# Retention: v and gate of each head by seven quarter-block products instead of eight, with x and y out of SBUF

### What is the reference?

```python
def retention_mixer(h, w_in, w_out):       # 4 heads, dk 256, dv 512, chunks of 128
    proj = h @ w_in                        # (512 x 1024) @ (1024 x 6144)
    q, k, v, gate = split(proj)            # per head 256, 256, 512, 512 columns
    q = rotary(q, pos); k = rotary(k, pos) * dk ** -0.5
    # over chunks: (q k^T * decay) v, plus q (decayed state of the earlier chunks)
    y = rms_unit(retained(q, k, v)) * silu(gate)
    return y @ w_out                       # (512 x 2048) @ (2048 x 1024)
```

### Which lines change?

A head's [v | gate] is one product of 512 x 1024 by 1024 x 1024. The left matrix is cut into quarters A11, A12, A21, A22 of 256 tokens by 512, the right one into B11 and B21 (v) and B12 and B22 (gate), of 512 x 512 each. Seven products replace eight: B11 with A11, B21 with A12, T1 with S1, T2 with S2, T3 with S3, B22 with S4, T4 with A22. S1 to S4 are sums of A, built once; T1 to T4 are sums of B, built for each head on VectorE, and the products are put together by five VectorE additions for each head. A head then splits nine units of weights instead of six, in three slots. B blocks are loaded into `raw` and into the memory of x, which is loaded again ahead of the end of `closing(0)`. y goes to DRAM after each head, and `closing(0)` loads it in pieces. The bias product of the setup moves behind the first two products. Heads are unrolled; in a head, retention output and y come after the Q columns of the next head.

```diff
+RET_UNITS = [(0, f) for f in ("B11", "B21", "Q", "K", "T1", "T2", "T3", "B22", "T4")] + [
+    (h, f) for h in range(1, RET_HEADS) for f in ("Q", "K", "B11", "T1", "T2", "B21", "T3", "B22", "T4")]
...
 # TensorE
+            def left_product(h, f, name, start, between=None):
...
+                for t in range(2):
+                    at = slice(t * P, (t + 1) * P)
+                    for k in range(4):
...
+                        mm = three(bank(ret_banks(h, name) + t), a_hi[:, k, at], a_lo[:, k, at], wh[:, k, :], wl[:, k, :],
+                                   start and k == 0, k == 3, shared=True)
...
+            left_product(0, "B11", "a", True, between=first_rows)
+            turn_rows(0, 3)
+            pe.wait_ge(ret_p1_copied, 2)
+            left_product(0, "B21", "a", False)
             # bias product (two matmuls), moved here
+            pe.wait_ge(h_split, ST)
+            pe.wait_ge(bias_cp, 1)
+            columns(unit(0, "Q"), unit(0, "Q") % 3, (6, 7))
+            columns(unit(0, "K"), unit(0, "K") % 3, (0, 1))
+            for h in range(RET_HEADS):
+                last = h == RET_HEADS - 1
+                if h:
+                    left_product(h, "B11", "a", True)
+                pe.wait_ge(rot_mul, 2 * h + 1 + (h > 0))
+                left_product(h, "T1", "c", True)
+                if h:
+                    pe.wait_ge(yT_made, ST * h)
+                    pe.wait_ge(qk_split, 2 * h + 2)
+                    scores_in(h, True)
+                left_product(h, "T2", "b", True)
+                if h == 0:
+                    pe.wait_ge(rot_mul, 2)
+                    pe.wait_ge(qk_split, 2)
+                    scores_in(h, True)
+                pe.wait_ge(inner_first, h + 1)
+                scores_in(h, False)
+                if h:
+                    pe.wait_ge(ret_p1_copied, 2 * h + 2)
+                    left_product(h, "B21", "a", False)
+                pe.wait_ge(ret_u2_made, h + 1)
+                left_product(h, "T3", "b", True)
+                pe.wait_ge(ret_u4_made, h + 1)
+                left_product(h, "B22", "c", False)
+                pe.wait_ge(ret_c22_made, h + 1)
+                left_product(h, "T4", "b", False)
+                if last:
+                    break
+                pe.wait_ge(ret_c12_made, h + 1)
+                pe.wait_ge(inner_rest, h + 1)
+                u = unit(h + 1, "Q")
+                columns(u, u % 3, (6, 7))
+                ret_out(h)
+                columns(u + 1, (u + 1) % 3, (4, 5))
+                pe.wait_ge(rot_mul, 2 * h + 3)
+                turn_y(h)
...
 # VectorE, ahead of the heads (first head)
+            unit_low(0, "K")
+            ret_whole("A11")
+            ret_add("S1", "A21", "A22", ALU.add)
+            ret_t(0, "T1")
...
+            ret_whole("A12")
+            ret_add("S2", "S1", "A11", ALU.subtract)
+            ret_left_low("S1")
+            unit_low(0, "T1")
+            rotate(0, 0)
+            ret_t(0, "T2")
+            ret_add("S3", "A11", "A21", ALU.subtract)
+            ret_add("S4", "A12", "S2", ALU.subtract)
+            ret_left_low("S2")
+            qk_low(0, 0)
+            unit_low(0, "T2")
+            rotate(0, 1)
+            ret_t(0, "T4")
+            ret_left_low("S3")
+            qk_low(0, 1)
+            ret_t(0, "T3")
+            for h in range(RET_HEADS):
+                last = h == RET_HEADS - 1
+                if h:
+                    rotate(h, 1)
+                    unit_low(h, "T2")
+                    qk_low(h, 1)
+                    unit_low(h, "B21")
+                    ret_t(h, "T4")
+                    ret_t(h, "T3")
+                    inner_decay(h, 0)
+                    unit_low(h, "T3")
+                    ret_u2(h)
+                else:
+                    ret_u2(h)
+                    unit_low(h, "T3")
+                    inner_decay(h, 0)
+                    ret_left_low("S4")
+                inner_decay(h, 1)
+                ret_u4(h)
+                unit_low(h, "B22")
+                inner_low(h)
+                v_rows_low(h, 0)
+                unit_low(h, "T4")
+                ret_c22(h)
...
 # one of the four sums of B, in the place of a block already split; one of the five sums of products
+                nc.vector.tensor_tensor(ret_sum(h, f), *whole, ALU.subtract).then_inc(ret_t_made, 1)
+                nc.vector.tensor_tensor(gated[:, 2:4, :], pair(ret_banks(h, "c")), rv_sum[:, 2:4, :], ALU.add).then_inc(ret_u4_made, 1)
```

More of the change, by code:

```diff
@@ L92, with unit @@
 S_PARTS = Order((0, f) for f in ("S1", "S2", "S4", "S3"))
+RET_LOADS = [(0, f) for f in ("B11", "B21", "Q", "K", "B12", "B22")] + [
+    (h, f) for h in range(1, RET_HEADS) for f in ("Q", "K", "B11", "B12", "B22", "B21")]
+RET_RAW = [dict(B11=0, B21=1, Q=2, K=3, B12=2, B22=3), dict(Q=0, K=2, B11=3, B12=1, B22=0, B21=2),
+           dict(Q=3, K=1, B11=0, B12=2, B22=3, B21=1), dict(Q=0, K=2, B11=3, B12=1, B22=0, B21=2)]
+RET_SUMS = Order((h, f) for h in range(RET_HEADS) for f in ("T1", "T2", "T4", "T3"))
+RET_S = Order((0, f) for f in ("S1", "S2", "S3", "S4"))
+def unit(h, f):
+    return RET_UNITS.index((h, f))
 def seventh(l, n):
@@ L261, in build @@
         yT_made = sem("yT_made")
+        y_stored = sem("y_stored")
+        y_in = [sem(f"y_in{i}") for i in range(2)]
         q_tile = sem("q_tile")
@@ L431, in closing_steps @@
             n = CLOSERS[c][1]
+            if c == 0:
+                for i in range(n - 3):
+                    step(i, i)
+                return
             pairs = (n - 4) // 2
@@ L450, in load, with load_ret @@
                 sp.dma_start(dst, src).then_inc(raw_in[slot], 16)
[L452 to L465, removed]
+            def load_ret(h, f):
+                dst = ret_raw(h, f)
+                if (h, f) == (0, "Q"):
+                    sp.wait_ge(pre_scaled, 2)
+                elif (h, f) == (0, "K"):
+                    sp.wait_ge(pre_scaled, ST)
+                elif (h, f) == (0, "B12"):
+                    sp.wait_ge(w_split, unit(0, "Q") + 1 + PRIME)
+                elif (h, f) == (0, "B22"):
+                    sp.wait_ge(w_split, unit(0, "K") + 1 + PRIME)
+                elif h:
+                    g, old = {"Q": (h - 1, "T2"), "K": (h - 1, "T3"), "B11": (h - 1, "B22"), "B12": (h - 1, "T4"),
+                              "B22": (h, "Q"), "B21": (h, "K")}[f]
+                    sp.wait_ge(w_split, unit(g, old) + 1 + PRIME)
+                    if f == "Q":
+                        sp.wait_ge(ret_t_made, RET_SUMS.at(0, h - 1, "T4"))
+                if f in "QK":
+                    src = ret_in_w[:, :, ("QK".index(f) * D + h * RET_DK):("QK".index(f) * D + (h + 1) * RET_DK)]
+                else:
+                    first = (4 * D if f[2] == "2" else 2 * D) + h * RET_DV
+                    src = ret_in_w[:, 4 * (f[1] == "2"):4 * (f[1] == "2") + 4, first:first + RET_DV]
+                dst = dst.rearrange("p (k n) -> p k n", k=src.shape[1])
+                if (h, f) == (0, "B11"):
+                    for half, done in enumerate((first_in, ret_in[0])):
+                        sp.dma_start(dst[:, 2 * half:2 * half + 2, :], src[:, 2 * half:2 * half + 2, :]).then_inc(done, 16)
+                    return
+                sp.dma_start(dst, src).then_inc(ret_in[RET_RAW[h][f]], 16)
@@ L473, in _, with first_closing @@
                 if t == 1:
[L474 to L484, removed]
+                    load_ret(0, "B11")
+            for n, (h, f) in enumerate(RET_LOADS[1:]):
+                load_ret(h, f)
+                if h and f == "B21":
+                    sp.wait_ge(inner_rest, h)
+                    sp.dma_start(decay[:], A["decay"][:, h * S:(h + 1) * S]).then_inc(decay_in, 16)
+            def first_closing():
+                u0, n = CLOSERS[0]
+                last = RET_HEADS - 1
+                for i, f in enumerate(("T3", "B22")):
+                    sp.wait_ge(w_split, unit(last, f) + 1 + PRIME)
+                    load(u0 + i, i, close_w[0][:, 2 * i:2 * i + 2, :])
+                load_y(0)
+                load_y(1)
+                for i in range(2, n):
+                    load(u0 + i, i % 2, close_w[0][:, 2 * i:2 * i + 2, :])
+                    if i == 5:
+                        sp.wait_ge(y_stored, 64 * RET_HEADS)
+                        sp.dma_start(g_pre[:], spread(A["norm_gains"][0][2], D)).then_inc(gpre_in, 16)
+                    load_y(i)
+                    if i == 3:
+                        sp.wait_ge(w_split, unit(last, "T4") + 1 + PRIME)
+                        for t in range(ST):
+                            sp.dma_start(x[:, t, :], A["x"][0, t * P:(t + 1) * P, :]).then_inc(x_in[t], 16)
+                        sp.dma_start(g_post[:], spread(A["norm_gains"][0][1], D)).then_inc(gpost_in, 16)
             def closing(c):
@@ new lines, in copy_first, with inner_high @@
+            def copy_first(h, t):
+                if h or t:
```

(191 more changed lines are left out.)

406 lines of the change are left out of this document (225 added, 181 removed).

### What does the profiler show before the change?

How to read it: one execution, slowest core, us unless ns; L and a number is a source line. 1 busy time by engine, 2 the same in 40 slices (tenths; PEclk the granted TensorE clock), 3 DMA queues, 4 the chain that set the end, 5 groups by cost and what they waited for, 6 DMA issues and landing times.

```text
span 1364.7 us, 19690 instructions
## 1 busy us (share of the span) xinstructions
PE 1342.4 (98%) x8124; PEld 1198.4 (88%) x8124; DVE 806.8 (59%) x879; ACT 533.4 (39%) x670; POOL 80.7 (6%) x129
## 2 busy tenths in 40 slices
PE   7999999999999999999999999999999999999997
PEld 5888888888889899999888898899788999998886
DVE  4634435262357788887333666767568888874342
ACT  4233333233234444443222455456354444443231
POOL 1000000000011000000000211221120000000001
PEclk9999999999999999999999999999999999999999
DMA  6322313341323233323224123223224233323221
GB/s 232 105 83 90 111 61 111 127 151 42 113 93 124 93 94 109 113 89 124 93 92 139 31 70 108 61 86 124 92 81 131 85 109 94 109 63 123 92 93 62
DMA packets 90871, 136.54 MB, mean 100 GB/s; under 512 B 3211, under 2 KB 69003, under 8 KB 90804
## 3 DMA queue, kind: packets, MB, share of 16 engines
q1 hardware_dynamic: 89088, 132.07, 29.8%
q10 hardware_dynamic: 1716, 3.51, 0.7%
HBM read 133.45 MB, written 4.21 MB: 101 GB/s over the span
## 4 chain that ended last, share of the span: by engine, by line
PE 93%; DVE 3%; POOL 1%; ACT 1%; DMA 0%; issue 0%; POOLq 0%; DVEq 0%; SPq 0%; ACTq 0%
PE ps L1474 30%; PE ps L1475 30%; PE ps L1476 30%; PE ps L1740 1%; PE ps L1520 1%; POOL rstd L597 1%; PE ps L1762 1%; PE ps L1761 1%; PE ps L1665 1%; PE ps L1750 0%; DVE tmp L1042 0%; DMA g_pre<-in_norm_gains 0%; DVE tmp L1058 0%; POOL spare_lo L621 0%; ACT junk L681 0%
## 5 line engine op out<-in xcount | busy, mean ns | idle before, releaser
L1024 DVE TENSOR_TENSOR w_lo<-raw,w_hi 128x2048 fp32r<-128x2048 f32 (+1 forms) x81 | 170.4, 2104 | 267.9 <-ACT w_hi L672 247.0
L1474 PE MATMUL ps<-h_hi,w_hi 128*128 128x256 f32 (+1 forms) x704 | 230.8, 328 | 0.0
L1476 PE MATMUL ps<-h_hi,w_lo 128*128 128x256 f32 (+1 forms) x704 | 229.9, 327 | 0.0
L1475 PE MATMUL ps<-h_lo,w_hi 128*128 128x256 f32 (+1 forms) x704 | 229.9, 327 | 0.0
L672 ACT ACTIVATE w_hi<-raw 128x2048 fp32r<-128x2048 f32 x67 | 128.1, 1912 | 208.8 <-PE ps L1476 206.7
L1474 PE MATMUL ps<-w_hi,act_hi 128*128 128x512 f32 x448 | 174.8, 390 | 0.1
L1476 PE MATMUL ps<-w_hi,act_lo 128*128 128x512 f32 x448 | 174.4, 389 | 0.0
L1475 PE MATMUL ps<-w_lo,act_hi 128*128 128x512 f32 x448 | 174.3, 389 | 0.0
L1474 PEld LDWEIGHTS ps<-h_hi,w_hi 128*128 128x128 f32 x704 | 133.9, 190 | 11.5 <-DVE w_lo L1024 0.2
L1476 PEld LDWEIGHTS ps<-h_hi,w_lo 128*128 128x128 f32 x704 | 133.9, 190 | 11.4
L1475 PEld LDWEIGHTS ps<-h_lo,w_hi 128*128 128x128 f32 x704 | 134.0, 190 | 11.0
(11 more groups left out here) (217 smaller groups left out, 2821.6 us busy)
## 6 DMA issues: line engine op xcount, KB each, us to landing
raw<-in_ret_w_in SPq DMA_DIRECT2D x23, 1024.0 KB, 5.1
raw<-in_ffn_w_down SPq DMA_DIRECT2D x22, 1024.0 KB, 5.0
raw<-in_ffn_w_up SPq DMA_DIRECT2D x24, 512.0 KB, 4.6
raw<-in_ffn_w_gate SPq DMA_DIRECT2D x24, 512.0 KB, 3.9
raw<-in_ret_w_out SPq DMA_DIRECT2D x8, 1024.0 KB, 4.9
raw<-in_diff_w_in SPq DMA_DIRECT2D x8, 1024.0 KB, 5.6
tmp<-in_ffn_w_gate SPq DMA_DIRECT2D x12, 512.0 KB, 4.1
tmp<-in_ffn_w_up SPq DMA_DIRECT2D x12, 512.0 KB, 4.5
```

The lines of the kernel that those rows point to most:

```text
L1024: nc.vector.tensor_tensor(out_ap, whole, high.bitcast(F32), ALU.subtract).then_inc(done, 1)
L1474: nc.tensor.matmul(out_ap, a_hi, b_hi, start=start, stop=False, skip_group_check=shared)
L1475: nc.tensor.matmul(out_ap, a_hi, b_lo, start=False, stop=False, skip_group_check=shared)
L1476: return nc.tensor.matmul(out_ap, a_lo, b_hi, start=False, stop=stop, skip_group_check=shared)
```

### How fast was the old version?

| what | value |
|---|---|
| median of three runs | 1366.38 us |
| profiled execution, its own time | 1366.52 us |
| its span in the trace | 1364.7 us |
| TensorE matmul (PE) busy | 1342.4 us, 98%, 8124 matmuls |
| VectorE (DVE) busy | 806.8 us, 59% |
| ScalarE (ACT) busy | 533.4 us, 39% |
| DMA, mean over the span | 100 GB/s |
| DVE busy between 130 and 230 us (heads) | 47.12 us |
| DVE busy between 460 and 580 us (seven products of the feed-forward) | 98.27 us |

### What was predicted before the run?

TensorE was taken to bound the retention heads. From 1366.4 us, 21.8 us of removed matmuls were subtracted and 7 us of new waits added, giving about 1351.5 us, with 1344.5 to 1360.5 us in 8 cases of 10.

### Faster or slower?

The edit hardly moved the run time (-0.41%).

The kernel with the change takes 1360.98 us (median of five runs, 1358.85 to 1362.79) against 1366.38 us before: a ratio of 0.9959, with a 95% interval of 0.9947 to 0.9972. It is faster, by 5.4 us of the 14.9 us forecast. The profiled execution took 1362.79 us, the longest of the five, with a span of 1360.8 us; before, 1366.52 us and 1364.7 us. PE has 8028 matmuls instead of 8124, 96 fewer.

A forecast was written before the change was run, and what follows sets the result against it.

The forecast's parts named there:

- the main term: Retention heads: 96 fewer TensorE matmuls over four heads, at 0.227 us each, save 21.8 us.
- the term for what is given back: Setup and first head: new waits of TensorE take back about 7 us of the saving.
- 96 matmuls fewer, 0.227 us each, are 21.8 us on the path: Retention heads: 192 matmuls a head become 168; at their full-stream spacing all the time saved shortens the kernel.
- No wait inside a head before, 12.4 us of waits at the first transposes: Kernel before: TensorE's waits are at the first transposes, little more than 12.4 us, so fewer matmuls in heads save time.
- VectorE keeps up in the later heads: Later heads: VectorE needs about 55 us a head, TensorE about 72 us; operands are ready early, so little waiting.
- The setup gives back 3 to 4 us: Setup: 2 to 3 us where B21 waits for copies of B11's rows, 1 us for the bias copy before Q.
- The first head gives back 4 us: First head: VectorE also owes S1 to S4 and two rotations while TensorE has little to do; 4 us lost.
- The way that was named to a slower kernel: Every head: TensorE waits for VectorE's in-order queue, 7 us each, ending near 1372 us; chance of slower 0.07.
- y goes through DRAM and x is loaded again: y's way through DRAM and x's reload: behind several units of work, DMA queues mostly idle, so free.

### Why was the prediction wrong?

The prediction was 1351.5 us, 1344.5 to 1360.5 us; the kernel takes 1360.98 us. The direction was right, and so was the main term. The step that failed is the term for what is given back: it was put at 7 us, and 21.5 us saved with 5.4 us left make it about 16 us. Part of it are waits that were priced too low, and part is TensorE's clock, which was in no term.

- **96 matmuls fewer, 0.227 us each, are 21.8 us on the path: right.** In the profile a head takes 72.3 us where it took 77.7 us, 21.5 us for four.
- **No wait inside a head before, 12.4 us of waits at the first transposes: right enough.** 10.1 us of the 12.4 us are there; the other three waits, 0.8 us each, lie behind the heads.
- **VectorE keeps up in the later heads: right.** Between the first y and the last head's end TensorE has no wait in the list of waits. VectorE was busy for 145.1 us between 130 and 330 us, which is 52 us for a head of 72.3 us; the step had about 55 us.
- **The setup gives back 3 to 4 us: too small.** In the profiled run it gave back 6.6 us: the first product of Q starts at 37.33 instead of 30.69 us. The two waits that the step priced came out as priced, 2.09 us for the copies of B11's rows (2 to 3 us) and 0.95 us for the bias copy (1 us). Two things were missing. One is a wait of 2.03 us ahead of the last transposes: the split of B21, which waits until 17.2 us for its load, was put ahead of the square of the last token tile in ScalarE's queue. The other is 2.75 us at half clock in B21's product. With the split behind the tile, and the copies ahead of the last high part, Q started at 33.08 us and the kernel took 1358.21 us. Not all of that is the order's doing: in a run that changed only VectorE's later work, B21's product ran at full clock and the bias product started 3.5 us earlier than in the profile of the change, with the setup's order as it was; there the new order started it only 0.7 us earlier still.
- **The first head gives back 4 us: too small, and the larger half of the miss.** From Q to the first y TensorE took 92.35 us for about 81.4 us of work, 11.0 us lost. The step named the right cause, VectorE's queue, and showed no sum for its 4 us. VectorE came to the bias copy at 36.42 us after 5.63 idle us, with all the sums of A still to do, and then ran without a gap to 76.6 us, so that TensorE waited 2.55 us for the scores and 2.85 us for the rest of them, 5.7 us with a short wait ahead of these. About 4.5 us more are half clock behind the waits. With four sums moved into the idle time and one of the sums of B moved behind the decay, that stretch took 87.57 us and the kernel 1357.13 us.
- **The clock was in no term.** Behind these waits TensorE's granted clock fell to 0.54 to 0.86 over stretches of 5 us: matmuls started 0.43 us apart (1.2 GHz) instead of 0.227 us (2.4 GHz). In the profiled run that made about 4.5 us of the 11.0 us, and 2.75 us of the time up to Q. With 47 useless matmuls at the places of the four waits the clock stayed at 1.00 and the kernel took 1358.41 us. The Trainium skill, "TensorE: Matmul & The Clock Gate", section "What's actually happening", names 1.2 and 2.4 GHz as the two clocks. The trace agrees with the first, 512 columns in 0.43 us; 0.227 us is a little more than the 0.213 us that 512 columns take at 2.4 GHz.

**The main cause of the measured 5.4 us:** four heads save about 21.5 us, and about 16 us are lost again, nearly all of it ahead of the first y: in the profiled run, the longest of the five, 6.6 us in the setup and 11.0 us in the first head. There TensorE waits for ScalarE's and VectorE's queues, which hold the setup and the sums of A at once, and runs at half clock behind some of the waits, about 7 of these 17.6 us. What the runs show of it is a part: with both orders changed together the kernel took 1354.79 us, 6.2 us less, while 3.0 us up to Q and 6.2 us behind it were still lost. How the miss divides between waits and clock in the other runs of the change stays open, as only the longest was profiled.

The way that was named to a slower kernel, a wait in every head, did not occur. That y goes through DRAM and x is loaded again cost at most about 1.4 us at the end of the last head, 0.8 us of it a wait.

### What carries over to other kernels?

Here a change that trades TensorE's work for work on the engines that feed it paid in the steady state, 5.4 us a head, and was charged in the prologue, 6.6 and 11.0 us: there the queues still hold the setup, and the new one-time work (the sums of A) comes on top. Write the first iteration's queue down from the moment at which the engine is free, not from the moment at which TensorE wants the result, and look for idle time ahead of it that can take some of the work. An operation that waits for a load should not stand in an engine's queue ahead of work that is ready: the square of the last token tile started at 19.07 us instead of 14.94 us behind such a split. The Trainium skill, "Perfetto Trace Analysis", section "Optimization Strategies", says it from the other end: where TensorE waits for other engines, those that block it are to be improved. The runs here agree, as two changes of order alone gave 6.2 us. Filling a wait with useless matmuls pays only where TensorE does wait; the nine that stood ahead of ready transposes cost 2.0 us.

### What was not expected of the hardware?

- Behind waits of 1.7 to 2.9 us matmuls ran at half clock in some runs; a wait then costs its own length and part of the next few microseconds. At 70.7 us TensorE had been in a nearly full stream for over 30 us, idled for 2.55 us, and its next matmuls started 0.43 us apart.
- The same waits do not always do this. B21's product took 8.42 us behind waits of 2.03 and 2.09 us in the profile of the change, and 5.67 us behind a wait of 2.09 us in the run in which only VectorE's later order differed. Behind the wait in the second layer the clock fell to 0.81 in the profile of the kernel before (1.70 us) and stayed at 1.00 in that of the change (1.79 us). The five runs of the change range over 3.94 us with mean granted clocks of 0.992 to 0.996, the longest run with the lowest; with TensorE kept busy the range is 0.36 us. The kernel before has such a range as well, 3.15 us in seven runs. That the clock makes the whole range is likely by this, but it was not shown run by run.
